# The first requests of a one-core transformer kernel, put in another order

**Profile.** One profiled execution on the slowest core, in us unless ns is written; L12 is line 12 of the kernel. 1 busy time (PEld: TensorE's weight loads), 2 busy tenths in 40 slices (PEclk: granted clock), 3 DMA queues, 4 the chain that ended last, 5 costly groups with the idle time before them and its releaser, 6 DMA issues. The chain is left out here.

```text
span 3221.5 us, 38728 instructions
## 1 busy us (share of the span) xinstructions
PE 2937.8 (91%) x15533; PEld 2270.3 (70%) x15533; DVE 1856.9 (58%) x2272; ACT 1409.2 (44%) x1799; POOL 13.5 (0%) x13
## 2 busy tenths in 40 slices
PE   6999899988799999999999989999779989799797
PEld 4799689777576676766766764448668767657796
DVE  3555454425688888888888830224444543345675
ACT  3221244324466676666666731223233333343554
POOL 0000000000000000000000000000000000000000
PEclk9999799999799999999999989899689999899898
DMA  4400364643799999989989973110012222201352
GB/s 158 144 1 1 138 228 171 262 144 132 275 361 345 351 342 346 347 339 345 350 334 352 359 277 94 62 53 4 14 61 92 92 92 79 78 35 40 120 182 79
DMA packets 94030, 585.86 MB, mean 182 GB/s; under 512 B 20400, under 2 KB 21504, under 8 KB 24480
## 3 DMA queue, kind: packets, MB, share of 16 engines
q1 hardware_dynamic: 91888, 580.26, 48.5%
q10 hardware_dynamic: 1968, 3.14, 0.3%
HBM read 582.31 MB, written 1.05 MB: 181 GB/s over the span
## 5 line engine op out<-in xcount | busy, mean ns | idle before, releaser
L2000 DVE TENSOR_TENSOR s_w_low<-weight_ring,s_w_high 128x2048 fp32r<-128x2048 f32 x336 | 759.7, 2289 | 127.0 <-ACT s_w_high L1939 123.2
L1939 ACT ACTIVATE s_w_high<-weight_ring 128x2048 fp32r<-128x2048 f32 x336 | 630.0, 1909 | 130.3 <-PE bank L1920 107.7
L254 DVE TENSOR_TENSOR s_w_low<-weight_ring,s_w_high 128x1024 fp32r<-128x1024 f32 x238 | 289.3, 1221 | 195.4 <-ACT s_w_high L239 195.2
L239 ACT ACTIVATE s_w_high<-weight_ring 128x1024 fp32r<-128x1024 f32 x238 | 249.5, 1051 | 282.9 <-PE bank L502 282.9
L502 PE MATMUL bank<-s_x_high,s_w_low 128*128 128x256 f32 (+1 forms) x1056 | 341.0, 323 | 28.9 <-DVE s_w_low L254 28.9
L1920 PE MATMUL bank<-s_w_high,s_x_low 128*96 128x512 f32 x896 | 356.4, 398 | 7.6 <-DVE s_w_low L2000 7.6
L1920 PE MATMUL bank<-s_w_high,s_x_high 128*96 128x512 f32 x896 | 356.8, 398 | 0.0
L1920 PE MATMUL bank<-s_w_low,s_x_high 128*96 128x512 f32 x896 | 354.4, 396 | 0.0
L502 PE MATMUL bank<-s_x_low,s_w_high 128*128 128x256 f32 (+1 forms) x1056 | 339.4, 321 | 0.0
L502 PE MATMUL bank<-s_x_high,s_w_high 128*128 128x256 f32 (+1 forms) x1056 | 339.2, 321 | 0.0
L356 PE MATMUL bank<-s_w_high,s_x_low 128*128 128x512 f32 x544 | 220.5, 405 | 59.8 <-DVE s_w_low L254 59.8
(11 more groups left out here) (468 smaller groups left out, 4164.8 us busy)
## 6 DMA issues: line engine op xcount, KB each, us to landing
weight_ring<-moe_w SPq DMA_DIRECT2D x336, 1024.0 KB, 6.7
weight_ring<-ada_w SPq DMA_DIRECT2D x48, 1024.0 KB, 6.1
weight_ring<-ffn_up SPq DMA_DIRECT2D x44, 1024.0 KB, 4.8
weight_ring<-ffn_w_in SPq DMA_DIRECT2D x22, 1024.0 KB, 4.9
weight_ring<-ffn_down SPq DMA_DIRECT2D x22, 1024.0 KB, 4.8
weight_ring<-ffn_w_down SPq DMA_DIRECT2D x11, 1024.0 KB, 4.8
weight_ring<-w_rkv_cols SPq DMA_DIRECT2D x8, 1024.0 KB, 8.3
weight_ring<-moba_qk SPq DMA_DIRECT2D x8, 1024.0 KB, 9.7
```

Of the source, the lines that this page charges most:

```text
L239: K.nc.scalar.activation(self.hi[:, b, :], self.source(c, i), ACT.Copy).then_inc(*self.high.up())
L254: K.nc.vector.tensor_tensor(self.lo[:, b, :], self.source(c, i), self.hi[:, b, :], ALU.subtract)\
L1939: nc.scalar.activation(halves(whi, kind, n, i), raw(kind, n, i), ACT.Copy).then_inc(S["high"].h, 1)
L2000: V.tensor_tensor(halves(wlo, kind, n, i), raw(kind, n, i), halves(whi, kind, n, i), ALU.subtract)\
```

**Starting point.**

| what | value |
|---|---|
| median of 3 runs | 3216.32 us |
| lowest, highest | 3211.57, 3219.78 us |
| the profiled execution, its time | 3223.3 us |
| the profiled execution, its span | 3221.5 us |
| TensorE matmul busy | 2937.8 us (91%) |
| VectorE busy | 1856.9 us (58%) |
| ScalarE busy | 1409.2 us (44%) |
| mean granted TensorE clock | 0.944 |
| moved by DMA | 585.86 MB |

**Computes.**

```python
x_prev = jnp.pad(x[:, :-1], ((0, 0), (1, 0), (0, 0)))
xx = x_prev - x
xm = x[None] + xx[None] * mu[:, None, None, :]
rkv = jnp.einsum('cbtd,cde->cbte', xm[:3], w_rkv)
r, k, v = rkv[0], rkv[1], rkv[2]
xw, xa, xg = xm[3], xm[4], xm[5]
w = -jax.nn.softplus(-(decay_w0 + jnp.tanh(xw @ decay_w1) @ decay_w2)) - 0.5
a = jax.nn.sigmoid(iclr_a0 + (xa @ iclr_a1) @ iclr_a2)
g = jax.nn.sigmoid(xg @ gate_g1) @ gate_g2
...
```

**Patch.** The twelve requests that the second block issued first, eight on SyncE's queue and four on ScalarE's (x, the low-rank weights, the mixing coefficients, the masks) are handed to `constants` as two functions and issued in the first block: SyncE's eight ahead of the condition's columns and the ring's six chunks, ScalarE's four as the first on its queue. `constants` is now called within `rwkv_front`. What each consumer waits for is as before.

```diff
-def constants(K):
+def constants(K, ahead, aside):
...
+        @block.scalar
+        def _(act):
+            aside(act)
+
         @block.sync
         def _(sp):
+            ahead(sp)
             sp.dma_start(K.cond[:, :, :], K.i["c_cols"]).then_inc(*K.early["cond_in"].up(16))
             K.stream(sp)
...
+        def ahead(sp):
+            fetch(sp, "x_loaded", (xT[:, :, :], i["x_cols"]))
+            fetch(sp, "low_loaded", (w1s[:, :, :], i["decay_w1"]), (a1s[:, :, :], i["iclr_a1"]),
+                  (g1s[:, :, :], i["gate_g1"]))
+            fetch(sp, "low2_loaded", (w2s[:, :], i["decay_w2"]), (a2s[:, :], i["iclr_a2"]),
+                  (g2a[:, :], i["gate_g2"][0:P, :]), (g2b[:, :], i["gate_g2"][P:160, :]))
+
+        def aside(act):
+            fetch(act, "mix_loaded", (mu[:, :, :], i["mu_cols"]), (cols[:, :, :], i["rwkv_cols"]))
+            fetch(act, "masks_loaded", (bones[:, :], i["head_block"]), (hsel[:, :], i["head_pick"]))
+
+        constants(K, ahead, aside)
         with K.begin() as block:
...
             @block.scalar
             def _(act):
-                fetch(act, "mix_loaded", (mu[:, :, :], i["mu_cols"]), (cols[:, :, :], i["rwkv_cols"]))
-                fetch(act, "masks_loaded", (bones[:, :], i["head_block"]), (hsel[:, :], i["head_pick"]))
                 fetch(act, "later_loaded", *loads)
...
             @block.sync
             def _(sp):
-                fetch(sp, "x_loaded", (xT[:, :, :], i["x_cols"]))
-                fetch(sp, "low_loaded", (w1s[:, :, :], i["decay_w1"]), (a1s[:, :, :], i["iclr_a1"]),
-                      (g1s[:, :, :], i["gate_g1"]))
-                fetch(sp, "low2_loaded", (w2s[:, :], i["decay_w2"]), (a2s[:, :], i["iclr_a2"]),
-                      (g2a[:, :], i["gate_g2"][0:P, :]), (g2b[:, :], i["gate_g2"][P:160, :]))
                 K.stream(sp)
...
-        constants(K)
```

**Estimate beforehand.** The prediction took the first 29 us to be bound by x's late transfer, then by the block boundary, with TensorE busy behind it. 3216.3 - 12.5 = 3203.8, about 3204 us, range 3197 to 3211.

**Outcome.** The edit hardly moved the run time (-0.42%).

The changed kernel took 3207.02 us (median of 20 runs, 3199.99 to 3214.36), the kernel before beside it 3219.76 us (median of 20, 3211.47 to 3226.86). The ratio is 0.9958, with a 95% interval of 0.9949 to 0.9967: 13.5 us less (0.0042 x 3219.76), between 10.6 and 16.4 us. The two medians alone differ by 12.7 us, which lies inside that interval.

What follows compares the result with a forecast made beforehand.

Steps and rivals of the forecast that it cites:

- x waits for the 6 MB in front of it: Kernel start, SyncE's queue: x, requested at 4.84 us, stands behind six 1 MB chunks; its transfer ended VectorE's wait at 22.97 us.
- its 15 us: Kernel start: time for the six chunks' 6 MB alone to transfer at 400 to 430 GB/s, about 15 us.
- x lands near 5 to 6 us and no longer sets the start; the block boundary does: Kernel start: x lands near 5 to 6 us; VectorE starts with the second block at 9 to 12 us, likeliest 10.5.
- The term: Kernel start: VectorE begins at 10.5 us instead of 22.97 us, a gain of 12.5 us.
- a queue that is full at its end: End of SyncE's first issuing: the last two requests were slow as if the queue was full; small transfers in front drain sooner.
- The low-rank weights are there in time: Kernel start: the low-rank weights, 1.1 MB behind x, land near 8 us, before the first mix is done.
- The ring's chunks land by 25 us and are needed some 30 us after TensorE begins: Early kernel: ring chunks, now last, land by about 25 us, first needed some 30 us after TensorE begins.
- Everything behind moves by the same amount: After the start: TensorE is busy in all 41 us of the next stretch, so an earlier start moves everything behind equally.
- A lower granted clock later could turn it into a loss: 300 to 480 us: clock falls from 0.86 to 0.75, TensorE's 158 us grow by 23, about 3227 us; chance of slower 0.04.
- The sum of the prediction: Whole kernel: 3216.3 - 12.5 = 3203.8, about 3204 us, range 3197 to 3211.

**Why the prediction was right.**

The main cause of the measured gain is the place of the first requests in SyncE's queue. In the kernel before, x (1 MB) and the low-rank weights (1.1 MB for the first products) stood behind six weight chunks, 6 MB, that are not used until 60.68 us. VectorE therefore began at 22.97 us and TensorE at 28.78 us; with the requests in front they began at 9.55 and 15.36 us. These 13.42 us agree with the gain in the time, 13.5 us (10.6 to 16.4).

Point by point:

- *x waits for the 6 MB in front of it.* Shown. (The rate that the prediction read as 400 to 430 GB/s is 385 to 435 in the fourteen slices of 1.5 us after the first three, which hardly changes its 15 us.) With the same requests in the first block but behind the ring, VectorE began at 24.25 us and the kernel was no faster than before (ratio 1.0016, 1.0003 to 1.0029). With the kernel before and the ring's first chunks issued in the second block behind x and the low-rank weights, VectorE began at 7.38 us and the ratio was 0.9956 (0.9942 to 0.9970). With x asked for on ScalarE's queue instead, at the same moment, it landed after 9.3 us instead of 18.1 us.
- *x lands near 5 to 6 us and no longer sets the start; the block boundary does.* Right: x landed at 5.75 us, and VectorE's wait ended with the change of blocks at 9.55 us. The prediction put that at 9 to 12 us, likeliest 10.5, and the gain at 12.5 us. The term was 0.95 us off. The fifteen requests were issued by 9.03 us, where the last one of the kernel before ended at 11.75 us: the two low-rank transfers that took 3.40 us at the end of the queue before took 1.08 us ahead of the ring. The prediction's reason, a queue that is full at its end, is not shown: the six chunks took 3.18 us at the end of the queue and 3.14 us at its front. In the kernel whose ring chunks are issued behind the block boundary, VectorE began 2.17 us earlier still.
- *The low-rank weights are there in time.* Right, if a little later than said: the largest of them landed at 9.57 us, not 8, and TensorE began on the first mix at 15.36 us. They had to be moved as well: with x, the coefficients and the masks alone in front, VectorE began at 5.77 us but TensorE only at 26.84 us, behind a low-rank weight, and the kernel was as slow as before (ratio 1.0007, 0.9995 to 1.0018).
- *The ring's chunks land by 25 us and are needed some 30 us after TensorE begins.* The transfers went on to about 30 us, 5 us later than said, as they had in the kernel before: all of the start's 10.6 MB come in by then, not the ring's 6 MB and x alone. That step missed, and cost nothing, as the first chunk is taken at 47.35 us, 32 us after TensorE began.
- *Everything behind moves by the same amount.* Right for the stage behind the start: the first product with a ring chunk went from 60.68 to 47.35 us (13.33 us), the first one of the value projection from 119.5 to 106.2 us. Further on it does not hold step by step in the two traces: the lead is 8.33 us near 350 us and 16.7 us at the end. That the whole kernel gained about what the start gained (medians 12.7 us apart) is a result of twenty runs each. How near the forecast came, 3 us, is in part luck: the later stages move by several microseconds from one execution to the next.
- *A lower granted clock later could turn it into a loss.* It did not turn it into one, but a small piece of it is in the trace. In the stretch of 180 us that the prediction named (300 to 480 us before), the clock went from 0.86 to 0.84 of full speed and TensorE's time from 158.24 to 159.60 us. The time at half the clock in it went from about 27 to about 37 us, and the same work of some 200 us around that took 3.9 us longer. Whether the change calls for that is not shown: in the five other traces of this case, the kernel before among them, this work took 195.7 to 200.3 us. In the long rest the clock went from 0.94 to 0.95.

The sum of the prediction, 3203.8 us, started from a median of 3216.32 us of three runs; over twenty runs the kernel before took 3219.76 us. That is 3.4 us more to start from. The medians differ by 12.7 us where 12.5 us were forecast, which takes 0.2 us back and leaves the 3.2 us between 3203.8 and the measured 3207.02 us.

The Trainium skill, page "DMA: Bandwidth & Descriptors", section "Queues, rings and completion order", says that a queue's descriptors are taken in ring order on each transfer engine and that the engine goes round the queues that have work. By that rule x waits for all that its own queue was asked for before; the trace agrees, with 18.1 us behind the chunks and 5.0 us ahead of them.

**What to carry to other kernels.**

At the start of a kernel, ask first for what the first instructions need, and for prefetches of later weights after that: here 6 MB that were first used at 47 us or later put the start off by 13.4 us, and the median of the whole kernel fell by 12.7 us without that. Move all that the first stage needs, for half of it brings next to nothing: the next transfer behind the prefetch becomes the wait. Where blocks end together, look also at what is still being issued in front of the boundary; once the data is early, the issuing of fifteen requests (until 9.03 us) sets the start. The smaller edit did as well: with nothing moved into the first block, and the prefetch's requests taken out of it, the kernel took 3203.56 us (3217.14 for the kernel before beside it).

**What the hardware showed that was not expected.**

- The queue of the issuing engine counts for when a transfer lands, at an unchanged total rate (385 to 437 GB/s in both kernels while the ring came in). With 6 MB ahead on SyncE's queue, 1 MB landed 18.1 us after its request on that queue and 9.3 us after it on ScalarE's.
- The other side of it: small transfers on ScalarE's queue are held up by a large one that goes first. The mixing coefficients (24 and 20 KB) landed 6.9 and 9.1 us after their requests in the kernel before, and 11.5 and 13.6 us after them with x in front of them on that queue.
- Issuing is not free. The same two requests took SyncE 3.40 us at the end of the queue before, 3.65 us with everything in the first block behind the ring, and 1.08 us when they stood ahead of the ring. Place alone does not explain it, as the ring's six requests took 3.14 us at the front and 3.18 us at the end; the cause was not found.
- TensorE's clock fell to half for a while in the same place of the work in both kernels, about 320 us into the kernel before and 307 us into the kernel after. Where it stayed there for about 37 us instead of 27, the same work took 204.2 us instead of 200.3. What sets how long it stays was not found.
